# Squared-ReLU MLP of a two-layer encoder step: the square moved from VectorE to ScalarE, and the order of the token, norm and weight work changed

## The diff under test

- ScalarE applies ReLU in place in PSUM and then squares in place; the VectorE square and the buffer `hr` are gone.
- The gain-scaled tokens `xg` are written within the preparation of the projection (before the MLP), in two pieces of six and two tiles.
- The norm factor: ScalarE copies the sums out of PSUM while it works on chunk 0, and does Ln and Exp at the end of that chunk.
- The token sums are made in the order T1, T2, T3, T4. Their low parts are made after the weight work of the first Strassen slab; TensorE waits for them product by product instead of before the slab.
- In the first up slab of chunks 1 to 3, S1, S2 and S4 are formed ahead of the partial sums. The residual addition of a chunk's last down slab comes after the weights of the next chunk's second slab, and the weight sums of the next chunk's first slab come before the third addition instead of after it.
- In the last slab of layer 1 the multiplications and additions onto x are interleaved.

```diff
-TJ = ("T1", "T3", "T2", "T4")
+TJ = ("T1", "T2", "T3", "T4")
-        hr = sb("hr", [P, 4, HALF], on=lm)
...
# GpSimd, split of a Strassen slab
-                pool.wait_ge(S("mlp_low"), count_at(low + 1, 4, a))
+                pool.wait_ge(S("mlp_low"), count_at(low - 3 if a is None and k == 0 else low + 1, 4, a))
...
# TensorE, in seven() and quarter()
+                        if tokens and right in TJ:
+                            pe.wait_ge(S("mlp_low"), (4 + SEVEN) * l + 1 + max(2, TJ.index(right) + 1))
...
-                            if first and i == PLAIN_UP:
-                                pe.wait_ge(S("mlp_low"), (4 + SEVEN) * l + 4)
-                            seven(i, at, tn)
+                            seven(i, at, tn, tokens=first and i == PLAIN_UP)
...
# ScalarE
                 squares(i, range(6))
                 high(i, gain, range(6))
+                if i in (2, 5):
+                    gained(i, gain, range(6))
                 high(i, gain, range(6, 8))
                 squares(i, range(6, 8))
+                if i in (2, 5):
+                    gained(i, gain, range(6, 8))
+
+            def gained(i, gain, kks):
+
+                for kk in kks:
+                    act.activation(xg[:, kk, :], x[:, kk, :], ACT.Copy, scale=col(gain, kk)).then_inc(S("mlp_act"), 1)
...
                 def hidden_relu(i, a=None):
-                    act.activation(hr[:], banks(GR["mlp", l, 0, "up", 0] + i), ACT.Relu).then_inc(S("mlp_act"), 1)
+                    act.activation(B, B, ACT.Relu).then_inc(S("mlp_act"), 1)
+                def hidden_square(i, a=None):
+                    B = banks(GR["mlp", l, 0, "up", 0] + i)
+                    act.wait_ge(S("mlp_act"), count_at(hidden_act(i) + 1, 12, a))
+                    act.activation(B, B, ACT.Square).then_inc(S("mlp_act"), 1)
...
                         if weights:
                             weights_raw(j + 1, a, ("A11", "A12"))
+                        if c == 0 and i == 1:
+                            g = GR["mlp", l, 0, "up", 0]
+                            group_ready(act, g)
+                            ch.mark(act.activation(rs[:].rearrange("p (b t) -> p b t", b=3),
+                                                   psum[:, 4 * (g % 2):4 * (g % 2) + 3, HALF:HALF + NW], ACT.Copy))
+                            ch.sync()
                         if i:
                             hidden_relu(j - 1, a)
                         if weights:
                             weights_raw(j + 1, a, ("A22",))
+                        if i:
+                            hidden_square(j - 1, a)
                         if seven:
                             copy_part(j, a)
...
                     hidden_relu(j, a)
+                    hidden_square(j, a)
                     hidden_high(j, a)
+                    if c == 0:
+                        ch.mark(act.activation(rs[:], rs[:], ACT.Ln, bias=epst[:]))
+                        ch.sync()
+                        act.activation(rs[:], rs[:], ACT.Exp, scale=-1.0).then_inc(S("rstd_ready"), 1)
...
-                for kk in range(DT):
-                    act.activation(xg[:, kk, :], x[:, kk, :], ACT.Copy,
-                                   scale=col(f"mlp{l}", kk)).then_inc(S("mlp_act"), 1)
                 for j in range(4):
                     act.wait_ge(S("mlp_added"), (4 + 4 * SEVEN) * l + j + 1)
                     act.activation(th[:, j], tf[:, j], ACT.Copy).then_inc(S("mlp_act"), 1)
-                norm_rstd(3 * l + 2, power=2)
                 chunk(0)
...
# VectorE
-                def hidden_square(i, a):
-                    g = g0 + i
-                    v.wait_ge(S("mlp_act"), count_at(hidden_act(i) + 1, 8, a))
-                    ch.mark(stt(banks(g), banks(g), 0.0, hr[:], ALU.max, MUL), S("hidden_part"))
...
# VectorE, in ups()
                         if next_seven:
                             weight_sums(j + i + 1, a, ("S3",))
-                        if i:
-                            hidden_square(j + i - 1, a)
+                        if next_seven and not i:
+                            weight_sums(j + i + 1, a, ("S1", "S2", "S4"))
                         if seven:
                             part_sum(j + i, a, 0)
-                        if next_seven:
+                        if next_seven and i:
                             weight_sums(j + i + 1, a, ("S1",))
                         if seven:
                             part_sum(j + i, a, 1)
-                        if next_seven:
+                        if next_seven and i:
                             weight_sums(j + i + 1, a, ("S2", "S4"))
                         if i:
                             hidden_low(j + i - 1, a)
                         if next_seven:
                             weight_low(j + i + 1, a)
+                        if c and i == 0:
+                            onto_x(j - 1, a)
+                        if (c, i) == (0, PLAIN_UP - 1):
+                            token_low()
...
                 def downs(c, a=None):
                     j = 8 * c + 4 if a is None else 4
-                    for i in range(4):
-                        if i == 3:
+                    for i in range(3):
+                        if i == 2:
                             weight_sums(j + 4, a)
-                            weight_low(j + 4, a)
                         onto_x(j + i, a)
+                    weight_low(j + 4, a)
...
                     for m in range(2):
-                        ch.mark(tt(bank(g, 2 * m + b)[:, 0:HALF], bank(g, 2 * m + b)[:, 0:HALF], RS[b], MUL))
-                    for m in range(2):
-                        ch.sync()
+                        step(lambda: tt(bank(g, 2 * m + b)[:, 0:HALF], bank(g, 2 * m + b)[:, 0:HALF], RS[b], MUL))
                         xx = x[:, 6 + m, t0:t1]
                         ch.mark(tt(xx, xx, bank(g, 2 * m + b)[:, 0:HALF], ADD), S("x_mlp"))
```

More of the change, by code:

```diff
@@ L50 @@
 PLAIN_UP = 2
-MLP_STEPS = 52
+MLP_STEPS = 48
 SEVEN = 16 - PLAIN_UP
@@ L1065, in mlp, with seven @@
                     half[name] = (th[:, j], tl[:, j])
-                def seven(i, at_, a):
+                def seven(i, at_, a, tokens=False):
                     g, n = g0 + 8 * at_ + i, n0 + 8 * at_ + i
@@ L1638, in hidden_relu, with hidden_act @@
                 def hidden_relu(i, a=None):
-                    act.wait_ge(S("hidden_part"), count_at(32 * l + 8 * (i // 8) + 2 * (i % 8) + 1, 8, a))
-                    act.activation(hr[:], banks(GR["mlp", l, 0, "up", 0] + i), ACT.Relu).then_inc(S("mlp_act"), 1)
+                    B = banks(GR["mlp", l, 0, "up", 0] + i)
+                    act.wait_ge(S("hidden_part"), count_at(16 * l + 4 * (i // 8) + i % 8 + 1, 4, a))
+                    act.activation(B, B, ACT.Relu).then_inc(S("mlp_act"), 1)
+                def hidden_act(i):
+                    return 60 * l + 12 + 12 * (i // 8) + 3 * (i % 8)
+                def hidden_square(i, a=None):
+                    B = banks(GR["mlp", l, 0, "up", 0] + i)
+                    act.wait_ge(S("mlp_act"), count_at(hidden_act(i) + 1, 12, a))
+                    act.activation(B, B, ACT.Square).then_inc(S("mlp_act"), 1)
                 def hidden_high(i, a=None):
-                    act.wait_ge(S("hidden_part"), count_at(32 * l + 8 * (i // 8) + 2 * (i % 8) + 2, 8, a))
+                    act.wait_ge(S("mlp_act"), count_at(hidden_act(i) + 2, 12, a))
                     act.activation(quads(hh, i % 8), banks(GR["mlp", l, 0, "up", 0] + i), ACT.Copy).then_inc(S("mlp_act"), 1)
@@ L2561, in token_parts, with token_low @@
                         part[name] = tf[:, j]
-                    v.wait_ge(S("mlp_act"), 44 * l + 8)
-                    for name, a_, b_ in (("T1", "B12", "B11"), ("T3", "B22", "B12"), ("T2", "B22", "T1"), ("T4", "B21", "T2")):
+                    v.wait_ge(S("mlp_act"), 60 * l + 8)
+                    for name, a_, b_ in (("T1", "B12", "B11"), ("T2", "B22", "T1"), ("T3", "B22", "B12"), ("T4", "B21", "T2")):
                         ch.mark(tt(part[name], part[a_], part[b_], SUB), S("mlp_added"))
+                def token_low():
                     for j, name in enumerate(TJ):
-                        v.wait_ge(S("mlp_act"), 44 * l + 8 + j + 1)
-                        tt(tl[:, j], part[name], th[:, j].bitcast(F32), SUB).then_inc(S("mlp_low"), 1)
+                        v.wait_ge(S("mlp_act"), 60 * l + 8 + j + 1)
+                        tt(tl[:, j], tf[:, j], th[:, j].bitcast(F32), SUB).then_inc(S("mlp_low"), 1)
                 def weight_sums(i, a=None, which=("S3", "S1", "S2", "S4")):
@@ L2609, in hidden_act @@
                 def hidden_act(i):
-                    return 44 * l + 12 + 8 * (i // 8) + 2 * (i % 8)
-                def hidden_square(i, a):
-                    g = g0 + i
-                    v.wait_ge(S("mlp_act"), count_at(hidden_act(i) + 1, 8, a))
-                    ch.mark(stt(banks(g), banks(g), 0.0, hr[:], ALU.max, MUL), S("hidden_part"))
```

(8 more changed lines are left out.)

## The program it belongs to

```python
def squared_relu_mlp(xn, w_up, w_down):
    h = jax.nn.relu(xn @ w_up)
    return (h * h) @ w_down

# in the layer
x = x + squared_relu_mlp(rmsnorm(x, p['norm_mlp'][l]), p['mlp_w_up'][l], p['mlp_w_down'][l])
```

## Where the time went without the edit

| what | before |
| --- | --- |
| median of 3 runs | 2194.22 us |
| profiled execution, own time | 2195.05 us |
| its span | 2193.3 us |
| PE busy | 2121.2 us (97%) |
| DVE busy | 1303.8 us (59%) |
| ACT busy | 639.8 us (29%) |
| POOL busy | 1273.1 us (58%) |
| granted clock, mean | 0.99 |

### Its profile

How to read it: one execution, slowest core, us unless ns; L and a number is a source line. 1 busy time by engine, 2 the same in 40 slices (tenths; PEclk the granted TensorE clock), 3 DMA queues, 4 the chain that set the end, 5 groups by cost and what they waited for, 6 DMA issues and landing times.

```text
span 2193.3 us, 38984 instructions
## 1 busy us (share of the span) xinstructions
PE 2121.2 (97%) x15551; PEld 1994.9 (91%) x15551; DVE 1303.8 (59%) x1881; ACT 639.8 (29%) x1092; POOL 1273.1 (58%) x1220
## 2 busy tenths in 40 slices
PE   9989999999899999999999999999999989999997
PEld 9988789989899999999999996677699989999997
DVE  6888884455545646575557644863754373736363
ACT  6224541323422314220201213422322251413132
POOL 7675666526566666766657652333554456666673
PEclk9999999999999999999999999999999999999999
DMA  6224235212222222224433324543231122222221
GB/s 220 78 87 145 102 138 209 78 36 81 77 78 84 80 87 83 91 106 148 156 150 121 145 98 154 208 156 118 101 143 70 39 78 78 80 94 79 92 82 59
DMA packets 41825, 236.11 MB, mean 108 GB/s; under 512 B 4673, under 2 KB 10049, under 8 KB 16585
## 3 DMA queue, kind: packets, MB, share of 16 engines
q1 hardware_dynamic: 24512, 157.57, 20.4%
q10 hardware_dynamic: 17160, 76.38, 9.2%
HBM read 200.05 MB, written 33.89 MB: 107 GB/s over the span
## 4 chain that ended last, share of the span: by engine, by line
PE 74%; DVE 15%; issue 4%; ACT 3%; POOL 2%; DMA 1%; DVEq 0%; ACTq 0%; POOLq 0%
PE psum L718 50%; PE psum L752 10%; PE psum L1078 9%; PE psum L738 3%; DVE xc L2747 1%; DVE wsx L2578 1%; DVE psum L2615 1%; DVE hl L2620 1%; DVE xnl L2918 1%; PE psum L768 1%; DVE xnl L2033 1%; DVE wsx L2576 1%; DVE wlo L2587 1%; DVE wsx L2580 1%; DVE xnl L2266 1%
## 5 line engine op out<-in xcount | busy, mean ns | idle before, releaser
L552 POOL TENSOR_TENSOR wlo<-raw,whi 128x512 fp32r<-128x512 f32 (+1 forms) x444 | 508.6, 1161 | 93.8 <-ACT whi L1424 71.2
L545 POOL TENSOR_SCALAR whi<-raw 128x512 fp32r<-128x512 f32 x272 | 212.6, 782 | 406.2 <-PE psum L718 303.2
L718 PE MATMUL psum<-xnh,whi 128*128 128x288 f32 (+1 forms) x1888 | 417.6, 297 | 13.1 <-ACTq L218 3.5
L718 PE MATMUL psum<-xnh,wlo 128*128 128x288 f32 (+1 forms) x1888 | 413.0, 295 | 0.0
L718 PE MATMUL psum<-xnl,whi 128*128 128x288 f32 (+1 forms) x1888 | 412.9, 295 | 0.0
L718 PEld LDWEIGHTS psum<-xnh,whi 128*128 128x128 f32 x1888 | 308.8, 189 | 20.4 <-issue 11.6
L718 PEld LDWEIGHTS psum<-xnl,whi 128*128 128x128 f32 x1888 | 308.4, 189 | 0.0
L718 PEld LDWEIGHTS psum<-xnh,wlo 128*128 128x128 f32 x1888 | 308.2, 189 | 0.0
L718 PE MATMUL psum<-hl,whi 128*128 128x288 f32 x992 | 212.9, 296 | 0.0
L718 PE MATMUL psum<-hh,wlo 128*128 128x288 f32 x992 | 211.0, 293 | 0.0
L718 PE MATMUL psum<-hh,whi 128*128 128x288 f32 x992 | 209.9, 293 | 0.0
(11 more groups left out here) (511 smaller groups left out, 4549.6 us busy)
## 6 DMA issues: line engine op xcount, KB each, us to landing
raw<-in_w SPq DMA_DIRECT2D x145, 1024.0 KB, 4.8
C<-in_C ACTq DMA_DIRECT2D x4, 1024.0 KB, 5.3
o_cp<-mvt ACTq DMA_DIRECT2D x4, 1024.0 KB, 6.3
o_cs<-C ACTq DMA_DIRECT2D x4, 1024.0 KB, 5.8
t_xc<-xc ACTq DMA_DIRECT2D x3, 1152.0 KB, 6.7
t_z<-mv ACTq DMA_DIRECT2D x3, 1152.0 KB, 4.9
t_q<-mq ACTq DMA_DIRECT2D x3, 1152.0 KB, 4.2
t_k<-mk ACTq DMA_DIRECT2D x3, 1152.0 KB, 4.2
```

What stands on the lines that cost most here:

```text
L545: pool.tensor_scalar(whi[:, s, c], raw[:, s, c], 1.0, 1.0, ALU.mult, ALU.mult).then_inc(S("slab_hi"), 1)
L552: ins = pool.tensor_tensor(wlo[:, s, c], raw[:, s, c], whi[:, s, c].bitcast(F32), ALU.subtract)
L718: ins = pe.matmul(bank(g, 2 * m + b)[:, 0:t1 - t0], W[wi][:, kk, m0 + m, :], r[:, kk, t0:t1], start=(at_first and wi == 0 and r is rh), st ...
```

## Expected

TensorE was taken to bound the MLP, with only its waits for split weights to win. From 2194.2 us, 8.8 for the token work and 5 for the residual addition gave 2180.4, say 2180.5 us, between 2168 and 2190.

## Measured

Run time stayed within half a per cent, up by 0.31%.

The changed kernel took 2201.4 us (median of 7 runs, 2199.95 to 2203.55), the kernel before 2194.22 us (7 runs, 2187.35 to 2196.75). The ratio is 1.0031 with a 95% interval of 1.0022 to 1.0040: slower by about 7 us. The profiled execution of the changed kernel took 2200.03 us, 5.0 us more than that of before (2195.05 us); its span is 2198.2 us.

What follows compares the result with a forecast made beforehand.

Steps and rivals of the forecast that it cites:

- The 32 removed squares are worth nearly nothing, as ScalarE's square puts the partial sum where it was.: Strassen slabs: removing 44 us of VectorE squares gains almost nothing, because the partial sum still needs ScalarE's copy, behind its square.
- strongest way to a slower kernel: ScalarE's queue releases the copy about 1 us late in 20 slabs: 20 us, ending about 2200 us; slower overall had 0.06.
- Moving the residual addition gives about 5 us back.: The residual addition before the second slab's sums causes a third of the other 16 waits, 16.4 us; moving it saves 5.
- The token work out of the way saves 4.4 us per layer.: First two Strassen slabs: of about 8.8 us lost per layer, 4.4 is saved after new waits, 8.8 in all.
- the middle ones: During the first Strassen slab: some 1 us waiting for ScalarE's copy of the first product, queued behind the low parts.
- The tail is worth nothing.: Last slab of layer 1: interleaving the multiplications and additions onto x gains nothing.

## Looking back

### Why the prediction was wrong

The forecast was 2180.5 us, faster by 14; the kernel took 2201.4 us, slower by 7. The kernel is bounded by TensorE as long as the other engines have a slab's weights ready within its 11.4 us. Of the 21 us between forecast and result, the profiles put 10.0 in chunks 1 to 3 of the MLP (5.0 us slower instead of 5 faster), 7.1 in chunk 0 (1.7 us faster instead of 8.8) and 1.7 elsewhere; the medians lie 2.2 us further apart than the profiles.

**The main cause.** In chunks 1 to 3 the weights of the third and fourth up slab come at the pace of VectorE's cycle. It was 12.7 us before (11.8 us in the last chunk of layer 0, where S1, explained below, was short) and is 12.7 us in the changed kernel. The 1.37 us square that VectorE lost did not shorten it, since VectorE then waited 2.20 us for ScalarE's copy of the first product, queued behind ScalarE's own square of 1.12 us. That is why nothing was won. What was lost on top came from S1, the VectorE sum of two weight blocks that follows the partial sum. VectorE now came to it always just after (0.01 to 0.13 us) GpSimd had begun its subtraction for another weight sum, S3, and had to wait for its end: S1 took 1.72 to 1.83 us in twelve slabs of twelve, 21.27 us in all against 15.65 before, when it had escaped that subtraction in five of them at 0.69 to 0.84 us. With the copy put before the square, and nothing else changed, the kernel took 2186.2 us, 15.2 us less; with only GpSimd's subtraction started later, S1 took 0.69 us everywhere and the kernel 2196.9 us.

**"The 32 removed squares are worth nearly nothing, as ScalarE's square puts the partial sum where it was."** Right about the place: from VectorE's sum of the hidden values to the partial sum it was 657.05 - 651.99 = 5.06 us before and is 655.58 - 650.45 = 5.13 us after. The step that failed is to stop there and call the rest unchanged. With the square moved alone the kernel took 2198.2 us, 3.7 us more than before. What comes after the partial sum depends on who starts first, VectorE or GpSimd, and about 0.1 us decided over 1 us. In the kernel before S1 took 1.73 us in the slab that the forecast was read from, and 0.69 us in others; the forecast did not look at it. Its strongest way to a slower kernel was a copy released 1 us later than reckoned, at 2200 us. That this is close to the measured time is luck: the partial sum came only 0.07 us later than reckoned, and the loss was in what followed.

**"Moving the residual addition gives about 5 us back."** It gave 0.6 us in the waits it was meant for. Those before the second up slab of chunks 1 to 3 were 5.2 us in all before, 2.2 us in two chunks and 0.2 in the other four; after they are 0.7 to 0.9 us in all six. I had counted a third of the waits to them without looking where they lay, and had VectorE finish earlier than it does: its sums run beside GpSimd's subtractions and take 1.7, 1.6 and 1.6 us (0.7 alone), so the addition ends at 650.2 us, 0.6 us after TensorE is through with the slab. With the addition alone moved back the kernel took 2204.9 us, 3.5 more than the changed kernel, so the place itself was not the loss.

**"The token work out of the way saves 4.4 us per layer."** The mechanism came in the main as told: the wait of 6 us per layer fell to 1.0 us, and new waits of 0.60, 0.52, 0.71 and 2.84 us came in the slab and behind it. The reason given for the middle ones was wrong: the forecast had ScalarE's copy late, but the copy was ready 4.5 us before VectorE, busy with the low parts and a weight sum, came to use it. The size was off: the low parts took 8.41 us for the 5.17 I carried over from a moment at which GpSimd was idle, the last wait was 2.84 for 2 us, and in layer 1 the clock was granted at 0.87 in the slab behind it, which took 12.94 us for 11.4. The five waits, 5.7 us, are as long as the one they replace; chunk 0 as a whole gained 1.7 us, both layers together, and not 8.8. With the low parts put back early the kernel took 2198.4 us, no more than with them deferred.

**"The tail is worth nothing."** The last slab and the norm behind it are 0.3 us longer in the profile; no run took the tail alone.

Not explained: some 1.4 us of the 5.0 between the two profiles lie outside the stretches above. The largest piece, 2.0 us more, lies between the MLP's last up slab of layer 0 and the norm sums of layer 1's MLP, where the code is nearly the same; the profiles of this study range there from 895.5 to 900.8 us without a pattern. The medians differ by 7.2 us, 2.2 more than the profiles. One part of that is the clock behind the wait of 2.84 us: it fell in one layer in the profile of the changed kernel, but in both layers, 1.5 us each, in two other kernels with the same waits in chunk 0 (that with the copy first and that with the addition moved back).

### What to carry to other kernels

Work taken off an engine is worth its time only if that engine's next step isn't waiting for the engine that took the work: look at what the receiving engine has behind it in its queue, and put short results that others wait for before long ones. When VectorE and GpSimd both read SBUF, don't carry a duration from one moment to another: look at the spread of the same instruction's times, and at who starts first; two operations released by the same result can meet in every pass, as here. A stall that is closed by pushing work behind it should be judged by all the waits up to the next point where the engine is again at its own pace.

### What the runs showed of the hardware

VectorE's and GpSimd's two-input operations on SBUF exclude each other for whole instructions: the same 128x512 sum took 0.69 us when by the record it began 0.01 us before GpSimd's subtraction, also 0.69 us in all twelve slabs of the kernel whose subtraction starts later, and 1.72 us when it began 0.12 us after it, that is, until the subtraction's end (656.06 + 1.29 = 657.35) and then another 0.55 us; the subtraction took 1.84 us for 1.30 when it was second. In all twelve slabs of the changed kernel S1 ended 0.54 to 0.55 us after the subtraction it met. The Trainium skill, on the page "SBUF — State Buffer", section "Who interferes with whom", says that a VectorE instruction with two SBUF inputs contends with a GpSimd instruction that reads SBUF. By the same page of the Trainium skill, section "SBUF: two separate sides", whichever of the two starts first has the shared ports for the whole instruction while the other is blocked. The traces agree with both: 0.69 against 1.72 us, and 1.84 against 1.30 us.

ScalarE's in-place ReLU and square in PSUM took 1.11 and 1.12 us for 128x1152, no more than the ReLU into SBUF before (1.11 to 1.14 us). TensorE's granted clock over the next slab was 0.87 (a part of the stretch at the lower of its two levels, 1.2 GHz, the rest at 2.4 GHz) after a wait of 2.83 us in one layer and stayed full after a wait of 2.84 us in the other. Four kernels of this study have these waits, with 2.83 to 2.85 us in each layer; the slab behind was 1.5 us longer in six of the eight places and ran at the full clock in two.
